# Experts' results added to the rows of h2 in DRAM, instead of stored apart and summed at the end

### What does this kernel compute?

```python
h = h + mixed @ w_out[l]                       # the kernel's H2
u = _rmsnorm(h, norm2_w[l])
# top-1 of 4 groups, then top-2 of its 8 experts: two experts of 32 for each token
expert = g_sel[:, None] * 8 + top_i            # (T, 2)
weights = g_w[:, None] * softmax(top_v)        # (T, 2)
yb = (silu(x @ w_gate[e]) * (x @ w_up[e])) @ w_down[e]     # d_ff = 512
h = h + sum over the token's two experts of weight * yb
return _rmsnorm(h, final_norm_w)
```

### What does the change do?

YT goes. GpSimd's indirect DMAs carry `compute_op=ALU.add` and add a result to its token's row of H2 (index t instead of 2t + k). Since two experts can add to one row, they wait for each other: expert ex's own adds wait for all adds of ex - 1, and its overflow add waits for its own adds; that overflow add is issued one pass later, and the down weights of expert ex + 4 behind the own adds. In stage F the tiles of H2 are loaded behind the gate, and VectorE only scales.

```diff
-    YT = dscr("YT", [2 * OWN, D], F32)
...
+            def add_ov(ex):
+                e.wait_ge(st_y[ex % NYB], STC[ex] - 16)
+                e.wait_ge(d_wo, 3 * (ex + 1))
+                e.wait_ge(d_y, DN0[ex] + 5)
+                e.indirect_dma_start(out=H2[:, :], ... ap=yixo[ex % NYB] ...,
+                                     in_=yso[ex % 2], ..., compute_op=ALU.add).then_inc(st_y[ex % NYB], 16)
+            def add_own(ex):
+                s = ex % NYB
+                if ex > 0:
+                    e.wait_ge(st_y[(ex - 1) % NYB], STC[ex - 1])
+                e.wait_ge(d_wt, 4 * (ex + 1))
+                e.wait_ge(d_y, DN0[ex] + 3)
+                e.indirect_dma_start(out=H2[:, :], ... ap=yix[s][:, 0:1] ..., in_=ysb[s], ..., compute_op=ALU.add)
+                e.indirect_dma_start(out=h_half, ... ap=yix[s][:, 1:2] ..., in_=ysc[s], ..., compute_op=ALU.add)
             for ex in range(NEXP):
                 e.wait_ge(p_dn, DN0[ex + 1])
                 if has_ov(ex + 2):
                     gather_w(ex + 2)
                     e.wait_ge(p_tx, TX["to", ex][0] + 1)
                     gather_rows(ex + 2)
+                if has_ov(ex - 1):
+                    add_ov(ex - 1)
                 if ex + NBUF < NEXP:
-                    load_expert(e, ex + NBUF)
-                e.wait_ge(d_wt, 4 * (ex + 1))
-                e.wait_ge(d_y, DN0[ex] + 3)
-                ... own stores to YT and, if has_ov(ex), the overflow store
+                    load_gate_up(e, ex + NBUF)
+                add_own(ex)
+                if ex + NBUF < NEXP:
+                    load_down(e, ex + NBUF)
...
             e.wait_ge(p_dn, DN0[NEXP - 2])
             e.dma_start(out=fnbc, in_=vecs[2:3, :].partition_broadcast(128)).then_inc(c_fn, 16)
-            for io in range(NTO):
-                e.dma_start(out=hl[io], in_=H2[io * 128:(io + 1) * 128, :]).then_inc(ld_h, 16)
...
         def sp_F(e):
+            for io in range(NTO):
+                e.dma_start(out=hl[io], in_=H2[io * 128:(io + 1) * 128, :]).then_inc(ld_f[io % NF], 16)
+                if io >= NF - 1:
+                    store_out(e, io - NF + 1)
...
         def dve_F(e):
-                    e.tensor_tensor(out=hl[io], in0=hl[io], in1=yg[b][:, 0:D], op=ALU.add).then_inc(d_hy, 1)
-                    e.wait_ge(d_hy, 2 * io + 1)
-                    e.tensor_tensor(out=hl[io], in0=hl[io], in1=yg[b][:, D:2 * D], op=ALU.add).then_inc(d_hy, 1)
...
-    rvec[:, 124:140] = 2 * (np.arange(NTO)[None, :] * 128 + np.arange(128)[:, None])
+    rvec[:, 124:140] = (np.arange(NTO)[None, :] * 128 + np.arange(128)[:, None])
```

More of the change, by code:

```diff
@@ L324, in build_program @@
         ob = [sb("ob%d" % i, [128, D]) for i in range(3)]
-        AR.off = ME
-        yg = [sb("yg%d" % i, [128, 2 * D]) for i in range(NF)]
-        assert AR.off <= OVW
         gates = {n: sem("gate_" + n) for n in ("pe", "act", "dve", "pool", "sp")}
@@ L1597, in build_program @@
         ld_ov, ld_xs, ld_xv = sem2("ld_ov"), sem2("ld_xs"), sem2("ld_xv")
-        pl_ov, d_ov, d_tr, ld_h = sem("pl_ov"), sem("d_ov"), sem("d_tr"), sem("ld_h")
+        pl_ov, d_ov, d_tr = sem("pl_ov"), sem("d_ov"), sem("d_tr")
         st_y = [sem("st_y%d" % i) for i in range(NYB)]
@@ L1630, in build_program, with load_gate_up @@
         DN0 = [3 * ex + 2 * min(ex, NOV) for ex in range(NEXP + 1)]
-        def load_expert(e, ex):
+        def load_gate_up(e, ex):
             b = ex % NBUF
@@ L1637, in load_expert @@
                 e.dma_start(out=wub[b].rearrange("p c n -> p (c n)"), in_=WUS[k]).then_inc(ld_wgu[b], 16)
-                e.dma_start(out=wdb[b].rearrange("p c n -> p (c n)"), in_=WDS[k]).then_inc(ld_wd[b], 16)
                 return
@@ L1641, in load_expert, with load_down @@
             e.dma_start(out=wub[b], in_=ewu[ex].rearrange("(p c) n -> p c n", c=8)).then_inc(ld_wgu[b], 16)
-            e.dma_start(out=wdb[b].rearrange("p c n -> p (c n)"), in_=ewd[ex]).then_inc(ld_wd[b], 16)
+        def load_down(e, ex):
+            b = ex % NBUF
+            src = WDS[PRE.index(ex)] if ex in PRE else ewd[ex]
+            e.dma_start(out=wdb[b].rearrange("p c n -> p (c n)"), in_=src).then_inc(ld_wd[b], 16)
+        def load_expert(e, ex):
+            load_gate_up(e, ex)
+            load_down(e, ex)
         def pool_M(e, bw, by, by2, bx):
@@ L1647, in pool_M @@
             wd_rows = ewd.rearrange("x p n -> (x p) n")
-            y_half = YT.rearrange("r (h c) -> (r h) c", h=2)
+            h_half = H2.rearrange("r (h c) -> (r h) c", h=2)
             def gather_w(b):
@@ L1673, in pool_M @@
             gather_w(1)
+            def add_ov(ex):
+                e.wait_ge(st_y[ex % NYB], STC[ex] - 16)
+                e.wait_ge(d_wo, 3 * (ex + 1))
+                e.wait_ge(d_y, DN0[ex] + 5)
+                e.indirect_dma_start(out=H2[:, :], out_offset=bass.IndirectOffsetOnAxis(ap=yixo[ex % NYB], axis=0),
+                                     in_=yso[ex % 2], in_offset=None, bounds_check=by, oob_is_err=False, compute_op=ALU.add).then_inc(st_y[ex % NYB], 16)
+            def add_own(ex):
[4 more added lines that the diff above has]
+                e.wait_ge(d_y, DN0[ex] + 3)
+                e.indirect_dma_start(out=H2[:, :], out_offset=bass.IndirectOffsetOnAxis(ap=yix[s][:, 0:1], axis=0),
+                                     in_=ysb[s], in_offset=None, bounds_check=by, oob_is_err=False, compute_op=ALU.add).then_inc(st_y[s], 16)
+                e.indirect_dma_start(out=h_half, out_offset=bass.IndirectOffsetOnAxis(ap=yix[s][:, 1:2], axis=0),
+                                     in_=ysc[s], in_offset=None, bounds_check=by2, oob_is_err=False, compute_op=ALU.add).then_inc(st_y[s], 16)
             for ex in range(NEXP):
@@ L1880, in numbers @@
                     e.wait_ge(st_y[s], STC[ex - NYB])
-                e.scalar_tensor_tensor(out=f, in0=tr[:, :, 1], scalar=float(ex), in1=tr[:, :, 0], op0=ALU.not_equal, op1=ALU.add).then_inc(d_wt, 1)
+                e.tensor_copy(out=f, in_=tr[:, :, 0]).then_inc(d_wt, 1)
                 e.scalar_tensor_tensor(out=w, in0=tr[:, :, 1], scalar=float(ex), in1=tr[:, :, 2], op0=ALU.is_equal, op1=ALU.mult).then_inc(d_wt, 1)
@@ L1895, in numbers_ov @@
                     e.wait_ge(st_y[s], STC[b - NYB])
-                e.scalar_tensor_tensor(out=yixo[s], in0=tr[:, 1:2], scalar=x, in1=tr[:, 0:1], op0=ALU.not_equal, op1=ALU.add).then_inc(d_wo, 1)
+                e.tensor_copy(out=yixo[s], in_=tr[:, 0:1]).then_inc(d_wo, 1)
                 e.scalar_tensor_tensor(out=w, in0=tr[:, 1:2], scalar=x, in1=tr[:, 2:3], op0=ALU.is_equal, op1=ALU.mult).then_inc(d_wo, 1)
@@ L1950, in build_program, with store_out @@
         ld_f, st_out = [sem("ld_f%d" % i) for i in range(NF)], [sem("st_out%d" % i) for i in range(3)]
-        d_hy, a_fn, d_ob = sem("d_hy"), sem("a_fn"), sem("d_ob")
+        a_fn, d_ob = sem("a_fn"), sem("d_ob")
         def sp_F(e):
[L1954 to L1964, removed]
+            for io in range(NTO):
+                e.dma_start(out=hl[io], in_=H2[io * 128:(io + 1) * 128, :]).then_inc(ld_f[io % NF], 16)
+                if io >= NF - 1:
+                    jo = io - NF + 1
+                    store_out(e, jo)
+            for jo in range(NTO - NF + 1, NTO):
+                store_out(e, jo)
             for b in range(3):
                 e.wait_ge(st_out[b], 16 * len(range(b, NTO, 3)))
+        def store_out(e, jo):
+            e.wait_ge(d_ob, jo + 1)
+            e.dma_start(out=out_d[jo * 128:(jo + 1) * 128, :], in_=ob[jo % 3]).then_inc(st_out[jo % 3], 16)
         def act_F(e):
             for io in range(NTO):
-                e.wait_ge(d_hy, 2 * (io + 1))
+                e.wait_ge(ld_f[io % NF], 16 * (io // NF + 1))
                 if io > 0:
@@ L1984, in dve_F @@
             e.wait_ge(c_fn, 16)
[L1985 to L1990, removed]
-                    e.tensor_tensor(out=hl[io], in0=hl[io], in1=yg[b][:, 0:D], op=ALU.add).then_inc(d_hy, 1)
-                    e.wait_ge(d_hy, 2 * io + 1)
-                    e.tensor_tensor(out=hl[io], in0=hl[io], in1=yg[b][:, D:2 * D], op=ALU.add).then_inc(d_hy, 1)
[L1994 to L2000, removed]
+            for jo in range(NTO):
+                e.wait_ge(ld_f[jo % NF], 16 * (jo // NF + 1))
+                e.wait_ge(a_fn, 3 * jo + 3)
+                if jo > 2:
+                    e.wait_ge(st_out[jo % 3], 16 * (jo // 3))
+                e.scalar_tensor_tensor(out=ob[jo % 3], in0=hl[jo], scalar=rs3[:, jo % 2:jo % 2 + 1], in1=fnbc, op0=ALU.mult, op1=ALU.mult).then_inc(d_ob, 1)
         block = es.enter_context(nc.Block())
@@ L2053, in gpsimd_program @@
             gate(e, "pool", 4)
-            pool_M(e, e.to_reg(NEXP * 128 - 1), e.to_reg(2 * OWN - 1), e.to_reg(4 * OWN - 1), e.to_reg(NROW - 1))
+            pool_M(e, e.to_reg(NEXP * 128 - 1), e.to_reg(OWN - 1), e.to_reg(2 * OWN - 1), e.to_reg(NROW - 1))
             gate(e, "pool", 5)
```

### What did one profiled run look like?

One profiled execution on the slowest core, in us unless ns is written; L12 is line 12 of the kernel. 1 busy time (PEld: TensorE's weight loads), 2 busy tenths in 40 slices (PEclk: granted clock), 3 DMA queues, 4 the chain that ended last, 5 costly groups with the idle time before them and its releaser, 6 DMA issues.

```text
span 1652.7 us, 32313 instructions; the slowest of 8 cores (1614.7 to 1652.7 us)
## 1 busy us (share of the span) xinstructions
PE 1168.2 (71%) x10108; PEld 740.8 (45%) x10108; DVE 820.7 (50%) x1770; ACT 642.3 (39%) x1539; POOL 629.3 (38%) x713
## 2 busy tenths in 40 slices
PE   2889999998547666739940687868788878787500
PEld 1445555555224444516630454545555545555300
DVE  1446767665435368964463243433343433333367
ACT  2646676666457996653410111111111111111133
POOL 1225555543334343313337353534443444443100
PEclk8999999999655798969965798989998999999855
DMA  9678988974679669368724299999999999999898
GB/s 190 149 142 162 165 163 147 156 156 100 122 191 210 183 175 247 120 163 267 239 95 192 53 168 227 172 183 214 183 213 185 223 186 213 183 215 194 284 280 330
DMA packets 115138, 307.37 MB, mean 186 GB/s; under 512 B 35764, under 2 KB 69812, under 8 KB 96604
## 3 DMA queue, kind: packets, MB, share of 16 engines
q0 software_dynamic: 47424, 166.28, 53.3%
q1 hardware_dynamic: 67548, 139.02, 27.7%
HBM read 533.48 MB, written 133.39 MB: 404 GB/s over the span
## 4 chain that ended last, share of the span: by engine, by line
PE 40%; DMA 28%; issue 11%; ACT 7%; DVE 6%; POOL 5%; POOLq 1%; SPq 1%; ACTq 0%; DVEq 0%
DMA arena<-XB,arena 16%; PE p_pf L458 9%; PE p_pf L1801 5%; PE p_pf L1750 4%; DMA out<-arena 3%; PE p_pf L478 3%; ACT arena L1219 2%; PE p_pf L1762 2%; DMA arena<-KS 2%; DMA arena<-w_in 2%; PE p_pb L1195 2%; DMA H<-arena 1%; PE p_pf L499 1%; DMA KS<-arena 1%; PE p_pb L1347 1%
## 5 line engine op out<-in xcount | busy, mean ns | idle before, releaser
L458 PE MATMUL p_pf<-arena 128*128 128x512 bf16 x1024 | 239.7, 383 | 6.2 <-DMA arena<-w_in 6.2
L1750 PE MATMUL p_pf<-arena 128*128 128x192 bf16 x2048 | 183.9, 251 | 7.0 <-issue 4.8
L1750 PEld LDWEIGHTS p_pf<-arena 128*128 128x128 bf16 x2048 | 176.0, 100 | 22.7 <-issue 17.6
L1838 ACT ACTIVATE arena<-p_pf 128x192 f32<-128x192 f32 x128 | 39.0, 329 | 362.3 <-PE p_pf L1750 342.5
L458 PEld LDWEIGHTS p_pf<-arena 128*128 128x128 bf16 x1024 | 97.2, 99 | 114.5 <-issue 10.6
L1219 ACT ACTIVATE arena<-p_pf,arena 128x512 bf16<-128x512 f32 x192 | 128.5, 824 | 28.2 <-PE p_pf L1168 27.4
L1653 POOL DMA_INDIRECT arena<-ewg,arena x30 | 31.0, 1034 | 281.4 <-PE p_pf L1801 271.4
L1762 PE MATMUL p_pf<-arena 128*128 128x512 bf16 x480 | 112.5, 378 | 16.7 <-DVE arena L1918 8.5
L1918 DVE TENSOR_TENSOR arena<-arena,p_pf 128x192 bf16<-128x192 f32 x128 | 42.7, 353 | 135.7 <-ACT arena L1838 101.7
L1195 PE MATMUL p_pb<-arena 128*64 128x128 bf16 (+1 forms) x1280 | 68.2, 247 | 48.8 <-POOL arena L1241 19.3
L1241 POOL TENSOR_TENSOR arena<-arena 128x512 bf16<-128x512 bf16 x48 | 57.0, 1188 | 102.5 <-ACT arena L1219 102.5
(11 more groups left out here) (264 smaller groups left out, 2630.3 us busy)
## 6 DMA issues: line engine op xcount, KB each, us to landing
arena<-xw SPq DMA_DIRECT2D x48, 512.0 KB, 6.0
arena<-ewg POOLq DMA_DIRECT2D x22, 1024.0 KB
arena<-ewu POOLq DMA_DIRECT2D x22, 1024.0 KB
arena<-ewd POOLq DMA_DIRECT2D x22, 1024.0 KB, 28.2
XB<-arena SPq DMA_DIRECT2D x19, 1032.0 KB, 17.4
arena<-YT SPq DMA_DIRECT2D x16, 1024.0 KB, 11.7
WGS<-ewg POOLq DMA_DIRECT2D x10, 1024.0 KB, 12.7
WUS<-ewu POOLq DMA_DIRECT2D x10, 1024.0 KB, 13.0
```

The costliest lines, as they stand in the source:

```text
L458: ins = e.matmul(t[:, 0:c1 - c0], lhsT=xnT[i % 2][:, c, :], rhs=wtile[c0][:, c, :], start=(c == 0), stop=(c == 7))
L1750: ins = e.matmul(pf[u % 3][:, t * 256:t * 256 + CAP], lhsT=w[:, c, fc * 128:(fc + 1) * 128], rhs=xT[ex % 2][:, c, :], start=(c == 0), stop ...
L1838: e.activation(out=sgb[q % 2][:, 0:CAP], in_=pf[u % 3][:, 0:CAP], func=AF.Silu).then_inc(a_sl, 1)
```

### How long did it take before?

| | |
|---|---|
| time, median of 3 (lowest to highest) | 1651.95 us (1651.39 to 1694.58) |
| profiled execution: slowest core | 1652.7 us (its span; cores 1614.7 to 1652.7) |
| stage M, from the first store to YT to the landing of the last | 951.1 to 1565.0 us |
| stage F, from the first load of YT to the end | 1570.5 to 1652.7 us |
| busy, share of the span: PE, DVE, ACT, POOL | 71%, 50%, 39%, 38% |

### What happened to the run time?

The edit cost 3.0% of the run time.

The changed kernel takes 1697.88 us (median of 5 runs) against 1651.95 us before: a ratio of 1.0303, interval 1.023 to 1.0376. It is slower by 3.0%.

A forecast was written before the change was run, and what follows sets the result against it. DMA was taken to bound stages M and F. From 1652 us, 30 went for stage F's smaller traffic and 45 came for the adds' extra read: 1667 us, range 1632 to 1705.

The forecast's parts named there:

- what bounds both stages: Stages M and F: both bound by DMA, engines busy 0.98 to 1.00 in M and 0.85 to 0.99 in F.
- what stage F gives back: Stage F: moves 16.8 MB instead of 25.2 MB, 49 to 55 us instead of 82, so 27 to 33 us less.
- the price of the add by itself: Stage M: the add's extra read as one plain 16.8 MB transfer, 49 to 55 us of DMA time, taken as 45.
- the new waits should cost little: Stage M: while GpSimd waits for the last add, two weight loads are still queued; no us in the sum.
- the end of stage M: Last two experts: H2's early loads leave, last landing took 7.74 us; chained last adds eat what that frees.
- the gather of the overflow rows: Stage M: would have one load fewer ahead of it, a reason for cheap waits; no size given.
- The rival: Stage M, from the plain-store run's forecast: waits delay weight loads, stage stays 675 to 688 us, kernel about 1690; no chance given.

### Why was the prediction right in direction and too low?

The prediction said 1667 us, within 1632 to 1705, and gave 0.60 to a time within 2% of before and 0.30 to one slower by over 2%. The kernel took 1697.88 us, 3.0% more than the 1651.95 us before: inside the range, but in the outcome to which it gave 0.30. The direction and the gain in the last stage were forecast; that the range held the time is owed to its width, for stage M took 75 us more where the sum had 45, and nothing in the sum stood for the other 30. The comparison is of stage M (the experts) and stage F (the final norm), by the medians of the cores.

**Right: what bounds both stages.** It held that DMA bounds them. In the changed kernel TensorE gets through its unchanged program more slowly in stage M: on the slowest cores the DMA engines are 0.98 to 0.99 busy as before and move 180 to 184 GB/s instead of 196.

**Right: what stage F gives back.** 27 to 33 us were forecast from 16.8 MB instead of 25.2 at 307 to 346 GB/s. It went from 81.2 to 53.1 us, 28 less; with plain stores in place of adds it took 52.5.

**Right in kind, a little high: the price of the add by itself.** It counted the read of the destination as one more transfer of 16.8 MB and took 45 us of it. The kernel of before with adds in place of its stores, no waits and no new order, spends 37 us more in stage M (610 to 647). In its packets, on one core, the results hold the 16 DMA engines for 84 us instead of 41, 43 more, so the price that the prediction put on the extra read was about right as engine time.

**Wrong: "the new waits should cost little".** This is the term that was mis-sized; the sum has nothing for it, with the argument that two weight loads stay queued while GpSimd waits. With plain stores the argument holds: order and waits together cost 4 us (610 to 614). With adds it doesn't. With the adds going to rows of their own (the old array of separate results), the new order of issues adds 19 us to the 647, all of it before the last expert's rows are loaded, and the waits another 25, of which about 22 lie behind the last expert's rows: there no loads are left to hide them, and the chain of the changed kernel shows landings of 2.71, 4.80 and 5.45 us one after another. In the changed kernel itself stage M took 685 us, and most of the 75 us, 66, lie ahead of the last expert's rows. Going by the runs one after another, the add accounts for 32 of these (559 to 591), the order for 19 (to 610), the waits for 5 (to 615), and the last 10 (to 625) come with the shared rows and the other differences of the changed kernel, which no run takes apart. With what the two stages measured the sum is 1652 - 28 + 75 = 1699 us, against 1697.88.

**Wrong in size: the end of stage M.** The chained adds were expected to eat only what the removed loads of H2 free there. From the last expert's rows to stage F's first load it takes 59.7 us, and 50.2 before: 9.5 us more.

**Wrong: that the gather of the overflow rows would have one load fewer ahead of it.** The three weight loads of a pass are still issued between one pass's gather and the next; only the place of the third among the adds has changed. TensorE's waits for these rows rose: on the core that was slowest before, from 85.7 to 164.7 us. With plain stores in the new order they are 109.0 us on this core, with adds in the old order 104.2, and with adds in the new order without the waits 153.8. So neither the adds nor the order alone makes most of the rise, and the waits between adds are hardly needed for it.

**The main cause.** The result is slower because a DMA that adds costs more DMA time than one that stores, and stage M has none to spare. On one core a result's 4 KB packet takes 367 ns in the changed kernel and 161 with plain stores, which is 91 instead of 41 us of all 16 engines. Taking compute_op away and leaving order, waits, destinations and stage F as changed brings stage M from 685 to 614 us and the kernel from 1.0303 to 0.9883 times the time of before, 1612.5 us. The rival, that the chain of waits alone starves the loads of the experts, is refuted for this order of issues by that run. With adds the DMA engines aren't starved either, up to the last experts: their share stays at 0.97 to 0.99 on all cores (1000 to 1450 us). On rows of their own, leaving the waits out shortens the stage by 25 us, 5 of them ahead of the last expert's rows. Starving is real in another order: with all three loads ahead of the own adds the DMA share falls to 0.79, stage M takes 746 us and the kernel 1749.69.

**Still open.** Of the 71 us that the adds cost with order and waits in place, 34 come only from the two together (37 + 4 = 41 of 75). The steps are measured (19 for the order, 25 for the waits, on rows of their own), but why the order by itself makes adds dearer was not isolated. The DMA share hardly moves with it (1.00 to 1.02 with the old order, 0.98 to 1.00 with the new one) while the rate goes from 188 to 193 GB/s down to 183 to 186 (all cores, 1060 to 1510 us); the new order with plain stores and without waits was not run. That the add's own cost is its read of the destination is inferred: the longer packets are measured, the read itself is in no count. Each stage length is the median of the 8 cores in one profiled execution; the cores lie within 15 us of their median.

### What carries over to other kernels?

- Moving a sum from a late pass into accumulating DMAs saves the late pass its loads and sends a bill to where the results are made, here a larger one. Price it there: in a stage whose DMA share is 0.98, 16.8 MB of adds cost 37 us without order and waits and 71 with those that they were given here, while the late stage got back 28.
- Where a DMA is waited for before the next may be issued, ask what stands behind it in the queue. Here one 1 MB load behind the own adds kept the engines at 0.98; with it in front they fell to 0.79. At the end of a loop nothing stands behind, and a chain shows its whole latency.
- If the same bytes can be stored plainly to a place of their own, the read afterwards may be cheaper: here it cost 28 us, and adding instead cost at least 37.

### What did the runs show of the hardware?

- An accumulating indirect DMA occupies GpSimd for longer than a plain one: 1.64 us against 1.03 at the median for the own results, and 1.60 against 1.01 for the overflow ones. The weight loads issued directly behind an add show about 1.16 us instead of 0.60; with adds in the old order, where gathers stand in front of the loads, they show 0.60 to 0.63. The tile rows on core 6, changed kernel, then plain stores (minimum/median/maximum ns, first and last start):

```profile
L1692 POOL DMA_INDIRECT H<-arena x32: 1532/1643/1668, 939.1 to 1613.1; - x32
L1682 POOL DMA_INDIRECT H<-arena x30: 1533/1604/1611, 961.3 to 1602.2; - x30
```

```profile
L1692 POOL DMA_INDIRECT H<-arena x32: 959/1027/1037, 943.0 to 1550.1; - x32
L1682 POOL DMA_INDIRECT H<-arena x30: 959/1014/1019, 963.7 to 1540.5; - x30
```

- A 4 KB packet of an accumulating DMA takes the DMA engines more than twice as long as a stored one. In stage M on core 6 its mean is 161 ns with plain stores, 341 with adds in the old order and without waits, 367 in the changed kernel, and 340 in the run whose DMA engines are only 0.79 busy.
- The destination's read of an accumulating DMA is in no byte count of the profile. HBM reads are 516.71 MB with adds and with plain stores alike; what shows is 2,048 packets more (0.03 MB) on the software queue, a lower GB/s at an unchanged busy share, and a longer stage.
- The waits are there for two experts' adds to one row. The Trainium skill, DMA: Bandwidth & Descriptors, section "Two DMAs through the same engine are not ordered", says that placing two DMAs on one queue doesn't order the second behind the first's writes, and that the completion semaphore does. No run here left a wait out on shared rows, so none shows a lost sum; what the runs show is the price, 25 us with every result on a row of its own.
